# Order of VectorE's side products among the rotary steps, in the value rows of a two-block transformer kernel

### What does this kernel compute?

```python
# every layer: six vectors of modulation for the tokens x, six for the context
sh1, sc1, g1, sh2, sc2, g2 = jnp.split((silu_c @ ada_w[i] + ada_b[i])[:, None, :], 6, axis=-1)
csh1, csc1, cg1, csh2, csc2, cg2 = jnp.split(silu_cc @ ada_w[i] + ada_b[i], 6, axis=-1)
...
q, k, v = jnp.split(t @ wqkv, 3, axis=-1)        # projections, 1024 columns each
q, k = rope_2d(q, tables), rope_2d(k, tables)    # rotary turn of q and k, 512 tokens
```

### What was edited?

The six products of a group no longer stand behind its last rotary step. One stands behind the first step, one behind the second, two behind the third and two behind the fourth. The split for the next group still stands ahead of the third step, now behind the second product. The count of products in each group is as before: 6, 6, 4, 0.

```diff
                     if n == 2 and 1 <= g < groups - 1:
                         split(g + 1)
                     rope.vector(dve, g * each + n)
-                side.take(dve, 6)
+                    side.take(dve, 1 if n < 2 else 2)
             side.take(dve, side.count)
             side.biases(dve)
```

### Where does the old version spend its time?

The page is one execution under the profiler, slowest core; times in us unless marked ns, Lnnn a source line. Parts: engine busy times, 40 slices in busy tenths (PEclk is TensorE's granted clock), DMA queues, the critical chain, the costliest instruction groups (busy, mean ns, idle before and its releaser), DMA issues. The chain is left out here.

```text
span 3518.1 us, 46848 instructions
## 1 busy us (share of the span) xinstructions
PE 3286.2 (93%) x18690; PEld 2685.2 (76%) x18690; DVE 2272.6 (65%) x2962; ACT 1478.6 (42%) x1957; POOL 337.3 (10%) x217
## 2 busy tenths in 40 slices
PE   7998999999999998989999998889889989999996
PEld 5887768888887896778787868779677766777774
DVE  6467846656656327768776555575665357888885
ACT  5215733212122216733223443433433247777774
POOL 0021000000000000000000004321200013222221
PEclk9999999999999999999999999999989999999998
DMA  6540013453542221046654229211013249999993
GB/s 243 194 167 13 1 48 94 134 167 120 168 127 88 66 75 44 33 126 191 213 177 141 56 80 272 56 37 49 25 40 93 72 190 364 384 373 369 376 363 114
DMA packets 371656, 522.46 MB, mean 149 GB/s; under 512 B 19618, under 2 KB 313122, under 8 KB 345872
## 3 DMA queue, kind: packets, MB, share of 16 engines
q1 hardware_dynamic: 362112, 503.25, 42.6%
q0 software_dynamic: 9360, 16.72, 1.4%
HBM read 484.46 MB, written 51.90 MB: 152 GB/s over the span
## 5 line engine op out<-in xcount | busy, mean ns | idle before, releaser
L276 DVE TENSOR_TENSOR lo<-exp_raw,exp_hi 128x2048 fp32r<-128x2048 f32 x192 | 439.0, 2290 | 66.7 <-ACT exp_hi L3601 66.6
L3601 ACT CAST exp_hi<-exp_raw 128x2048 fp32r<-128x2048 f32 x192 | 366.4, 1913 | 113.5 <-PE exp_down_acc L265 49.7
L263 PE MATMUL ffn_acc<-normed_hi,up_w_hi 128*128 128x512 f32 x1008 | 358.5, 356 | 6.6 <-DVE lo L276 6.6
L264 PE MATMUL ffn_acc<-lo,up_w_hi 128*128 128x512 f32 x1008 | 358.7, 356 | 0.0
L444 DVE SCALAR_TENSOR_TENSOR aside_w<-aside_w,aside_c 128x1024 f32<-128x1024 f32 x176 | 209.0, 1220 | 27.2 <-DMA aside_w<-in_ada_t 21.3
L263 PEld LDWEIGHTS ffn_acc<-normed_hi,up_w_hi 128*128 128x128 f32 x1008 | 189.9, 188 | 38.5 <-DVE lo L276 8.6
L264 PEld LDWEIGHTS ffn_acc<-lo,up_w_hi 128*128 128x128 f32 x1008 | 190.1, 189 | 29.8
L263 PE MATMUL ffn_acc<-gated_hi,down_w_hi 128*128 128x512 f32 (+1 forms) x528 | 191.4, 363 | 15.5 <-DVE lo L276 15.4
L1370 ACT ACTIVATE conv<-ffn_acc,vecs 128x768 f32<-128x768 f32 (+1 forms) x88 | 73.2, 882 | 289.7 <-PE ffn_acc L265 289.0
L264 PE MATMUL ffn_acc<-lo,down_w_hi 128*128 128x512 f32 (+1 forms) x528 | 190.2, 360 | 0.0
L265 PE MATMUL ffn_acc<-normed_hi,lo 128*128 128x512 f32 (+1 forms) x528 | 188.8, 358 | 0.0
(11 more groups left out here) (664 smaller groups left out, 8951.3 us busy)
## 6 DMA issues: line engine op xcount, KB each, us to landing
exp_raw<-in_w_experts SPq DMA_DIRECT2D x192, 1024.0 KB, 9.0
aside_w<-in_ada_t SPq DMA_DIRECT2D x176, 512.0 KB, 6.3
up_w<-in_ffn_up SPq DMA_DIRECT2D x88, 512.0 KB, 5.2
x_rows<-dn_zero SPq DMA_DIRECT2D x42, 384.0 KB, 5.2
y_rows<-dn_zero SPq DMA_DIRECT2D x42, 384.0 KB, 5.3
ada_w<-in_ada_first SPq DMA_DIRECT2D x8, 1024.0 KB, 12.7
v<-in_ada_t SPq DMA_DIRECT2D x16, 512.0 KB, 6.7
down_w<-in_ffn_down SPq DMA_DIRECT2D x16, 512.0 KB, 3.8
```

The lines of the kernel that those rows point to most:

```text
L263: nc.tensor.matmul(out, left[0], right[0], start=start, stop=False)
L264: nc.tensor.matmul(out, left[0], right[1], start=False, stop=False)
L276: return engine.tensor_tensor(lo, value, hi.bitcast(F32), ALU.subtract)
L3601: nc.scalar.copy(hi[slot(e, j)][:], raw[tile(e, j)][:]).then_inc(tile_hi[j], 1)
```

### How long did it take before?

| | us |
|---|---|
| median of 3 runs | 3514.51 (3511.91 to 3520.2) |
| the profiled execution | 3519.98 |
| its span | 3518.1 |
| TensorE matmul busy | 3286.2 (93%) |
| VectorE busy | 2272.6 (65%) |
| ScalarE busy | 1478.6 (42%) |
| GpSimd busy | 337.3 (10%) |

### What did the forecast say?

TensorE was taken to be bound by waits for VectorE at ropes 6 and 10; 2.57 + 1.68 and 2.91 + 2.95, 10.1 us, off the median 3514.5 gave 3504.4, range 3499.5 to 3511.5.

### Faster or slower?

About level: a run takes 0.26% less time than it did.

The changed kernel takes 3504.02 us in the median of 12 runs, the kernel before 3513.39 us in 12 runs beside it. The ratio is 0.9974, with a 95% interval of 0.9964 to 0.9983: 9.1 us less, 6.0 to 12.6 (the two medians lie 9.4 apart). In a later comparison it was 0.9979 (0.9969 to 0.9990), with medians of 3506.92 and 3516.04.

The account below looks back on a forecast made before the run.

Parts of the forecast that it names:

- The bound: Around the block: TensorE waits 2.57 and 2.91 us at ropes 6 and 10 for VectorE, late behind six products awaiting landings.
- The course of the block: Ropes 0 to 12: every rotary step is done before TensorE needs its buffer; both waits go, saving 10.1 us.
- the margin at rope 11: Group 2: rope 9 is done at 242.2, TensorE's rope 11 asks at 243.5, 1.3 us to spare, the smallest margin.
- The landings: Side-product tiles: 3.8 us for lone or paired issues, 6.8 behind a weight tile; the weight tile itself 8.2.
- GpSimd beside the products: Rotary steps: a cosine step beside a product costs 0.7 us more; at worst rope 9's margin shrinks to 0.6.
- The clock: Behind the waits at ropes 6 and 10: half clock costs TensorE 1.68 and 2.95 us, saved with the waits.
- The sum: Whole block: 2.57 + 1.68 in group 1 and 2.91 + 2.95 in group 2, 10.1 us off the median.
- No wait came back: Rival at rope 10 or 11: late landings return one wait, gain 5.5 to 6, time 3508.7; chance 0.16.
- The slower case: Rival on VectorE between rope 3 and group 3's split: rotary steps chained to landings, up to 3527; chance 0.05.
- The rival of later gaps: Behind the block: three later gaps each 1.3 us worse bring the gain under 7, time 3508.3; chance 0.07.

Follow-up runs that it names:

- first further profile: The kernel before, unchanged, profiled a second time; from rope 0 to the next block's first matmul it took 86.83 us.

### Why was the prediction right?

The forecast was 3504.4 in a range of 3499.5 to 3511.5, faster with a chance of 0.67. Point by point:

- **The bound.** That TensorE waited at ropes 6 and 10 for VectorE, and VectorE for landings that a run of six asks for in turn, was right. It is shown by the run without landings, which has the order of before and the block of after. How much of job 5's landing was due to the weights right behind it, up to 1.4, is open.
- **The course of the block.** With the change rope 9 was to be done at 242.2 and was at 241.4; the weights of group 2 were to go out at 209.5 and did; rope 12 was to start at 252.83 and did at 252.93. That the margin at rope 11 (1.3, measured 2.2, and 1.6 in the second profile of the changed kernel) was the smallest was right too.
- **The landings.** The weights were costed at 8.2, and the two took 5.2 and 7.7. Jobs 6 and 12 each came 0.7 earlier: job 6 landed in 6.0 in place of 6.8, and job 12 was issued at 232.07 in place of 232.7. This step erred on the safe side.
- **GpSimd beside the products.** The price of 0.7, put on the cosine steps, was too small and on one side only. Job 0's product took 2.07 and job 13's 2.06, against 1.22. The prediction called the loss mutual on the strength of 3.25 for the low part, without a time of the same operation alone; the changed kernel has one, 2.29 at 244.56. Rope 8 slipped by 0.8, not by more than 2, and its addition waited 0.64 for the cosine step. All this cost TensorE nothing, as the steps behind had slack.
- **The clock, which was the term that was mis-sized.** The sum took 1.68 + 2.95 from one execution as the price of before. In the other two it was 1.6 + 0.1 each. The waits themselves, 5.5 in the sum, were 5.5 and 4.5. So the block's gain is 7.8 on average over three profiles and not 10.1. The runs gave 9.1 (6.0 to 12.6) and 7.4 (3.5 to 10.9) and do not decide between the two. The predicted time came out to 0.4 us all the same. A part of that is luck: the sum took a gain of 10.1 off 3514.51, and the kernel before then measured 3513.39 with medians 9.4 apart; and medians of one kernel differed by up to 3 us between comparisons.
- **The rivals.** No wait came back, in two profiles of the changed kernel. The slower case did not happen, but its mechanism is real: all six behind the first step gives +17.6, one tile in the ring +14.8. The rival of later gaps was right that the rest of the program scatters (span less the end of the block is 3229.5 to 3239.2 over all fourteen profiles), but nothing ties the sign of that to the change.

Set beside the mean of before, the experiments' blocks and ratios agree within the intervals: taken apart in group 0, 6.4 less in the block and 4.2 in the median; without landings 7.8 and 7.7; one behind each step 5.9 and 4.2; all first +16.3 and +17.6; ring of one +14.5 and +14.8. Group 1 alone, 3.3 less in the block, was 1.1 less by the ratio, with an interval of 6.0 less to 3.9 more. The two parts, 6.4 and 3.3, still add up to 1.9 more than the 7.8 of the whole, as each is one execution.

### What carries over to other kernels?

A run of small operations, each of which frees the buffer of the next but one's load, is as long as its landings, not as its work; before such a run is shortened, ask what waits behind it, and put the work that another engine waits for in between. Check the issuing queue with the same care: an even spread of the products made the block longer, because loads that wait for them stood ahead of a weight tile, until one number in SyncE's queue was changed too. And a stall of TensorE read from one profile carries a clock term that may be there or not; take a second profile before a gain is booked to a tenth.

### What was not expected of the hardware?

**The clock behind like waits.** TensorE's waits of 2.6 and 2.9 (kernel before), of 2.9 twice (its other profiles, rope 6), of 3.8, and of 6 to 16 were followed by 1.2 GHz, with 1.5 to 2.95 lost to the next rope. Waits of 1.2 to 1.9, but also of 2.55 (rope 10, first further profile) and of 2.9 (rope 11 in the run with all six first) were followed by 2.4 GHz. Between 2.5 and 2.9 the same idle time went either way. With the waits filled by matmuls the clock never fell. The Trainium skill (TensorE: Matmul & The Clock Gate, "What's actually happening") says that activity releases the clock and that the slow stretch varies from run to run; the traces agree.

**Who comes second waits.** In the changed kernel GpSimd's cosine steps and VectorE's products meet:

```profile
196.52 1.30 POOL L916 TENSOR_TENSOR qk<-qk,rotary 128x512 f32<-128x512 f32 x1 [2.39 <-PE rope_acc L911]
200.21 2.32 POOL L916 TENSOR_TENSOR qk<-qk,rotary 128x512 f32<-128x512 f32 x1 [2.39 <-PE rope_acc L911]
```

At 196.5 the cosine step was first and took its 1.30; the product that began at 196.82 took 2.07, to 198.89, which is the cosine step's end (197.82) and 1.07. At 200.16 the product was first and took 1.22; the cosine step took 2.32, to 202.53, which is the product's end (201.38) and 1.15. The two do not share, the later one waits for the earlier and then runs in about its own time. The Trainium skill says so (SBUF — State Buffer, "SBUF: two separate sides"): against a VectorE operation with two SBUF inputs, as the product is, the port pair is taken for a whole instruction by whichever starts first. Both directions are shown here, so a product between rotary steps can cost up to 1.1 on either engine, and that belongs into the margins.
